# Expert-in stage: routing laid between gate quads, gated one-hots on ScalarE, gates stored in 64-token halves

## The chip, the cores and the metric

The kernel runs on one core of a Trainium2 chip. The core has five engines that run side by side, each in the order of its own program, and meet through semaphores: TensorE (PE in the profile) multiplies matrices, VectorE (DVE), ScalarE (ACT) and GpSimd (POOL) work element by element, SyncE (SP) issues transfers. ScalarE and GpSimd issue transfers too. The metric is the device time of one execution in microseconds; three runs of the kernel before gave 5035.25, 5035.61 and 5037.48 us, median 5035.61 us.

## The reference, cut to what matters

One inference step of a two-layer trunk on 128 context tokens and 512 sample tokens, 1024 channels. Each layer ends in a PEER mixer, and the change touches only that:

```python
def peer(h, wq, k1, k2, u_tab, v_tab):          # 8 heads, 128 keys per side, top 16, 16384 experts
    q = (x @ wq).reshape(t, PEER_HEADS, 2, PEER_DK)
    s1, s2 = einsum('thd,hnd->thn', q[:, :, 0], k1), einsum('thd,hnd->thn', q[:, :, 1], k2)
    v1, i1 = lax.top_k(s1, 16); v2, i2 = lax.top_k(s2, 16)
    cand = v1[..., :, None] + v2[..., None, :]   # 256 sums per head
    sv, si = lax.top_k(cand, 16)                 # the 16 best; expert = i1 * 128 + i2
    gates = softmax(sv)
    act = gelu(einsum('phkd,pd->phk', u_tab[eidx], x))
    return einsum('phk,phkd->pd', gates * act, v_tab[eidx])
```

## The kernel before

The stage `experts_in_stage` (L466) runs once per layer. For the 512 sample tokens it computes gelu(U h) for all 16384 experts: 128 blocks `b` of 128 experts, each block 24 matmuls of 128x128 by 128x512 (L578; three products of split float32 numbers, eight chunks of channels). A block's weights are loaded by SP (`load`, L527), cast by ScalarE to the high part (`split_hi`, L601), and VectorE makes the low part (`split_lo`, L665). ScalarE applies Gelu from PSUM (L625) and stores the block to `a_scratch` (L627).

Beside this the stage routes. The tokens go in tiles of 128: tile 0 is the context, tiles 1 to 4 the sample. For each tile TensorE makes 16 score products (L591, a score pass), ScalarE copies them out (L633), VectorE takes top 16 twice (`top16`, `route`), ScalarE makes the exponential (L636). For a sample tile the picks (first key, second key, gate; 128 per token) are transposed (L596) and copied to `tops` (L639). Then follow 32 gate quads, each for four tokens: VectorE makes one-hot rows of the second key for the four tokens in one instruction (L674), and for each token one of the first key times the gate (L677); TensorE multiplies the two (L565), which gives the token's 128x128 matrix of gates over all experts; ScalarE copies it from PSUM into `g` (L621). After a tile's last quad `g` is stored to `g_scratch` in four DMAs (L644). The next stage, expert-out, multiplies `g_scratch` and `a_scratch`.

The context tile takes no dense gates: its 128 x 128 picked rows are gathered by GpSimd (L657), one gather of 128 rows at a time into a ring of three, and VectorE takes a dot per gather (L763).

The order is written out by hand. Tile 0 has blocks 0 to 15, each sample tile 28 blocks (`PER`). `place(b)` (L507) gives a block's tile `k` and its place `r` in it: `r` 0 the score pass, 1 to 4 the first top 16, 5 to 8 the second, 9 to 11 the rest of the routing, 12 the transposes, 13 to 23 three gate quads per block, 24 to 27 the four stores. All buffers of the gates are double, of the weights triple, and the blocks have four PSUM banks.

Of the kernel before, what the change touches and what calls it, by code (L numbers as in the profile page):

```python
# [21 lines left out]
F32 = mybir.dt.float32  # L22
# [6 lines left out]
P = 128  # L29
# [436 lines left out]
def experts_in_stage(nc, m, tag, d, l, hi, lo, q_dram, a_dram, g_dram, x_dram, eidx, ew, eg):  # L466

    sm = Sems(nc, tag)
    raw_full, stored, row_full = ([sm(f"{x}{j}") for j in range(n)] for x, n in (("raw_full", 3), ("stored", 2), ("row_full", RING)))
# [4 lines left out]
    one1, one2, made, taken, steps, cand_used = (sm(x) for x in ("one1", "one2", "made", "taken", "steps", "cand_used"))  # L474
# [3 lines left out]
    with ExitStack() as es:  # L478
        sb = lambda n, shape, dt=F32: es.enter_context(nc.sbuf_tensor(tag + n, shape, dt))
        raw = sb("raw", [P, 3, D])  # L480
# [8 lines left out]
        keys = cand[:].rearrange("p h (n k) -> p (h n) k", k=P)  # L489
        rest = sb("rest", [P, 2, 2 * P])  # L490
        val, idx, idxf = sb("val", [P, NSC, TOPK]), sb("idx", [P, NSC, TOPK], U32), sb("idxf", [P, NSC, TOPK])
        sv, si = sb("sv", [P, PEER_HEADS, TOPK]), sb("si", [P, PEER_HEADS, TOPK], U32)
        pick = sb("pick", [P, 2, P], U32)
        pickf = rest[:, 0, :].rearrange("p (w n) -> p w n", w=2)
        rows = sb("rows", [P, 2, P])
        ex, gate = sb("ex", [P, PEER_HEADS, TOPK]), sb("gate", [P, PEER_HEADS, TOPK])
        den, rden = sb("den", [P, PEER_HEADS]), sb("rden", [P, PEER_HEADS])
        tops = sb("tops", [P, 3, P])
        oh1, oh2 = sb("oh1", [P, 2, QUAD, P]), sb("oh2", [P, 2, QUAD, P])
        g = sb("g", [P, P, P])  # L500
        ring = sb("ring", [P, RING, D])
        psums = [es.enter_context(nc.psum_tensor(f"{tag}ps{j}", [P, S_DEC], F32)) for j in range(4)]
# [3 lines left out]

        def place(b):  # L507

            k = 0 if b < PRE else 1 + (b - PRE) // PER
            return k, b - ROUTE[k]  # L510

        def quads(r):
            return range(QUADS * (r - FIRST_QUADS), min(QUADS * (r - FIRST_QUADS + 1), NQ)) if r >= FIRST_QUADS else range(0)

        dots = [[] for _ in range(P + 3)]
        n = 0
        for b in range(PRE, P):
            for _ in range(2 if place(b)[1] in (0, 12, 24, 26) else 1):
                dots[b].append(n)
                n += 1  # L520
        assert n == PAIRS, n

        @block.sync
        def _(sp):
            sp.dma_start(x_dram, m["xT"][:]).then_inc(spilled, 16)

            def load(b):  # L527
                if b >= 3:
                    sp.wait_ge(lo_done, b - 2)
                sp.dma_start(raw[:, b % 3], d["u"][l][b]).then_inc(raw_full[b % 3], 16)  # L530

            def load_scores(k):
                if k:
                    sp.wait_ge(cand_used, k)
                sp.dma_start(keys, d["keys"][l]).then_inc(keys_full, 16)
                if k:
                    sp.wait_ge(scored, k)
                else:
                    sp.wait_ge(spilled, 16)
                sp.dma_start(qt, q_dram[:, :, k * P:(k + 1) * P].rearrange("h p t -> p h t")).then_inc(q_full, 16)  # L540

            load(0)
            load_scores(0)
            load(1)
            for b in range(2, P):
                load(b)
                k, r = place(b)
                if r == 12 and k < DEC_TILES:
                    load_scores(k + 1)

        @block.tensor
        def _(pe):
# [5 lines left out]
            def quad(k, q):  # L558
                n = (k - 1) * NQ + q
                pe.wait_ge(one1, n + 1)  # L560
                pe.wait_ge(one2, n + 1)
                if n >= 2:
                    pe.wait_ge(taken, n - 1)
                for e in range(QUAD):
                    mm = nc.tensor.matmul(bank[q % 2][:, e, :], oh1[:, q % 2, e, :], oh2[:, q % 2, e, :], start=True, stop=True)  # L565
                mm.then_inc(made, 1)

            for b in range(P):
                k, r = place(b)
                todo = list(quads(r)) if k else []  # L570
                pe.wait_ge(lo_done, b + 1)
                if b >= 4:
                    pe.wait_ge(act_done, b - 3)
                for c in range(NC):
                    if todo and c in (1, 4, 7):
                        quad(k, todo.pop(0))
                    for n, (x, y) in enumerate(((whi, hi), (whi, lo), (wlo, hi))):
                        mm = nc.tensor.matmul(psums[b % 4][:], x[:, b % 3, c * P:(c + 1) * P], y[:, c, S_CTX:T],  # L578
                                              start=c == 0 and n == 0, stop=c == NC - 1 and n == 2)
                mm.then_inc(mm_done, 1)  # L580
                if r == 0:
                    pe.wait_ge(keys_full, 16 * (k + 1))
                    pe.wait_ge(q_full, 16 * (k + 1))
                    pe.wait_ge(h_taken, 2)
                    if k > 1:
                        pe.wait_ge(taken, (k - 1) * NQ)
                        pe.wait_ge(t_taken, k - 1)
                    if k:
                        pe.wait_ge(s_taken, 4 * k)
                    for h in range(NSC):  # L590
                        mm = nc.tensor.matmul(bank[h // 4][:, h % 4, :], qt[:, h, :], keys[:, h, :], start=True, stop=True)  # L591
                    mm.then_inc(scored, 1)
                if r == 12 and k:
                    pe.wait_ge(ready, k + 1)
                    for w, src in enumerate((rows[:, 0, :], rows[:, 1, :], gate[:].rearrange("p h k -> p (h k)"))):
                        mm = nc.tensor.transpose(bank[2][:, w, :], src, ident)  # L596
                    mm.then_inc(turned, 1)

        @block.scalar
        def _(act):  # L600
            def split_hi(b):  # L601
                act.wait_ge(raw_full[b % 3], 16 * (b // 3 + 1))
                if b >= 3:
                    act.wait_ge(mm_done, b - 2)
                nc.scalar.copy(whi[:, b % 3, :], raw[:, b % 3, :]).then_inc(hi_done, 1)

            split_hi(0)
            act.wait_ge(h_turned, 1)
# [3 lines left out]
            split_hi(1)  # L612
            for b in range(P):
                k, r = place(b)
                if b + 2 < P:
                    split_hi(b + 2)
                if r == FIRST_QUADS and k > 1:
                    act.wait_ge(g_stored, (k - 1) * (16 * STORES))
                for q in quads(r) if k else ():
                    act.wait_ge(made, (k - 1) * NQ + q + 1)  # L620
                    nc.scalar.copy(g[:, :, q * QUAD:(q + 1) * QUAD].rearrange("p i t -> p t i"), bank[q % 2][:]).then_inc(taken, 1)  # L621
                act.wait_ge(mm_done, b + 1)
                if b >= 2:
                    act.wait_ge(stored[b % 2], 16 * (b // 2))
                nc.scalar.activation(a_out[:, b % 2, :], psums[b % 4][:], ACT.Gelu_apprx_tanh).then_inc(act_done, 1)  # L625
                act.wait_ge(act_done, b + 1)
                act.dma_start(a_dram[b], a_out[:, b % 2]).then_inc(stored[b % 2], 16)  # L627
                if r == 0:
                    act.wait_ge(scored, k + 1)
                    if k:  # L630
                        act.wait_ge(ready, k)
                    for j in range(4):
                        nc.scalar.copy(sc[:, j * 512:(j + 1) * 512], bank[j][:].rearrange("p a b -> p (a b)")).then_inc(s_taken, 1)  # L633
                if r == 9:
                    act.wait_ge(exp_ready, k + 1)
                    nc.scalar.activation(ex[:], ex[:], ACT.Exp).then_inc(exp_done, 1)  # L636
                if r == 12 and k:
                    act.wait_ge(turned, k)
                    nc.scalar.copy(tops[:], bank[2][:, 0:3, :]).then_inc(t_taken, 1)  # L639
                if k and r >= PER - STORES:  # L640
                    act.wait_ge(taken, k * NQ)
                    i0 = (r - PER + STORES) * (P // STORES)
                    i1 = i0 + P // STORES
                    act.dma_start(g_dram[i0:i1, :, (k - 1) * P:k * P].rearrange("i p t -> p i t"), g[:, i0:i1]).then_inc(g_stored, 16)  # L644
# [4 lines left out]
            act.wait_ge(g_stored, 16 * STORES * DEC_TILES)  # L649
# [11 lines left out]
        def _(dve):  # L661
# [3 lines left out]
            def split_lo(b):  # L665
                dve.wait_ge(hi_done, b + 1)
                v.tensor_tensor(wlo[:, b % 3, :], raw[:, b % 3, :], whi[:, b % 3, :].bitcast(F32), ALU.subtract).then_inc(lo_done, 1)  # L667

            def one_hots(k, q):

                j, n, t0 = q % 2, (k - 1) * NQ + q, q * QUAD
                if n >= 2:
                    dve.wait_ge(made, n - 1)
                v.tensor_tensor(oh1[:, j], iota.unsqueeze(1).to_broadcast([P, QUAD, P]),  # L674
                                tops[:, 1, t0:t0 + QUAD].unsqueeze(2).to_broadcast([P, QUAD, P]), ALU.is_equal).then_inc(one1, 1)
                for e in range(QUAD):
                    last = v.tensor_scalar(oh2[:, j, e, :], iota, tops[:, 0, t0 + e:t0 + e + 1], tops[:, 2, t0 + e:t0 + e + 1],  # L677
# [1156 lines left out]
```

## Time and profile before

| what | us |
|---|---|
| median of three runs | 5035.61 |
| the profiled execution | 5031.5 |
| its span, first to last instruction | 5029.7 |
| TensorE busy | 4327.7 (86%) |
| VectorE busy | 3500.4 (70%) |
| ScalarE busy | 1431.3 (28%) |
| GpSimd busy | 1512.1 (30%) |

The mean granted clock of TensorE over the span is 0.935 of full speed. The two expert-in stages begin at 1152.2 and 3256.8 us of the span and end where the loads of expert-out begin, at 2172.9 and 4277.7. In the profile a tile has its layer and stage in front of its name: `p0u` is expert-in of layer 0, so `p0ups` are the PSUM banks of its blocks, `p0uwhi` and `p0uwlo` the weight parts, `p0uoh` the one-hots, `p0ubank` the PSUM of scores and quads, `p0ug` the gates. "Idle before" is the time an engine stood still just ahead of an instruction, and the name behind the arrow is what it waited for. Consecutive instructions overlap on an engine, so a count times a mean can be more than the busy time. ACTq and SPq are the issue of DMAs by ScalarE and SyncE.

### The profile page before, as it was taken

To read this page: it belongs to the slowest core of one execution; us is meant where nothing else is said; L and a number is where in the kernel's file an instruction comes from. 1 tells how busy PE (TensorE), PEld (TensorE's weight loads), DVE (VectorE), ACT (ScalarE), POOL (GpSimd) and SP (SyncE) were. 2 spreads that over 40 slices of the span, in tenths; PEclk is the share of its full clock that TensorE was granted. 3 is DMA by queue.
4 is the path that set the end of the run, shared out by engine and by line. 5 is a ranking of instruction groups with operands and counts; after the bars stand their busy time and mean duration, and the time that the engine had idled before them with its cause. 6 is when DMAs were issued, how large, how long until landed. Compare 5 with 4: busy or idle time off the path is not lost. (4 is left out here: it accounts for less than half of the span.)

```text
span 5029.7 us, 57753 instructions
## 1 busy us (share of the span) xinstructions
PE 4327.7 (86%) x21725; PEld 3581.8 (71%) x21725; DVE 3500.4 (70%) x5910; ACT 1431.3 (28%) x1806; POOL 1512.1 (30%) x844
## 2 busy tenths in 40 slices
PE   4987888578898898979999955998898978899997
PEld 1951688577777776768888745977776767788886
DVE  2468565426869696858888733179696876788887
ACT  1230100122343342422222231233342424222222
POOL 0000111000212122257777600002212221677774
PEclk8988999789999999989999977999999989999999
DMA  3235100124675757598888601355757666888885
GB/s 124 67 124 195 51 1 1 34 101 168 209 231 195 231 194 238 174 316 289 291 291 289 229 19 50 129 179 197 230 195 240 204 229 201 311 287 291 291 292 176
DMA packets 435029, 951.03 MB, mean 189 GB/s; under 512 B 32608, under 2 KB 185440, under 8 KB 429408
## 3 DMA queue, kind: packets, MB, share of 16 engines
q1 hardware_dynamic: 188000, 534.59, 31.9%
q0 software_dynamic: 73728, 268.47, 15.3%
q10 hardware_dynamic: 173056, 144.72, 8.6%
q8 instruction: 151, 2.47, 0.2%
q14 instruction: 94, 0.77, 0.0%
HBM read 794.56 MB, written 153.09 MB: 188 GB/s over the span
## 5 line engine op out<-in xcount | busy, mean ns | idle before, releaser
L578 PE MATMUL p1ups<-hi,p1uwhi 128*128 128x512 f32 x1024 | 429.5, 419 | 96.1 <-DVE p1uwlo L667 95.9
L578 PE MATMUL p0ups<-hi,p0uwhi 128*128 128x512 f32 x1024 | 429.0, 419 | 95.6 <-DVE p0uwlo L667 95.5
L657 POOL DMA_INDIRECT p1uring<-in_urows,p1eidx x128 | 186.5, 1457 | 924.8 <-DVE p1ew L763 692.1
L657 POOL DMA_INDIRECT p0uring<-in_urows,p0eidx x128 | 184.9, 1445 | 927.1 <-DVE p0ew L763 694.5
L877 PE MATMUL p1vps<-p1vwhi,p1vvhi 128*128 128x512 f32 x1024 | 399.4, 390 | 32.3 <-DVE p1vwlo L841 32.3
L877 PE MATMUL p0vps<-p0vwhi,p0vvhi 128*128 128x512 f32 x1024 | 399.7, 390 | 30.0 <-DVE p0vwlo L841 30.0
L823 POOL TENSOR_TENSOR p1vvlo<-p1vraw,p1vvhi 128x1024 fp32r<-128x1024 f32 x128 | 360.9, 2820 | 190.5 <-ACT p1vvhi L809 190.4
L823 POOL TENSOR_TENSOR p0vvlo<-p0vraw,p0vvhi 128x1024 fp32r<-128x1024 f32 x128 | 355.6, 2778 | 196.1 <-ACT p0vvhi L809 196.1
L578 PE MATMUL p1ups<-lo,p1uwhi 128*128 128x512 f32 x1024 | 410.9, 401 | 0.0
L578 PE MATMUL p1ups<-hi,p1uwlo 128*128 128x512 f32 x1024 | 410.2, 401 | 0.0
L578 PE MATMUL p0ups<-hi,p0uwlo 128*128 128x512 f32 x1024 | 410.1, 400 | 0.0
L578 PE MATMUL p0ups<-lo,p0uwhi 128*128 128x512 f32 x1024 | 410.0, 400 | 0.0
L877 PE MATMUL p0vps<-p0vwlo,p0vvhi 128*128 128x512 f32 x1024 | 399.4, 390 | 0.0
L877 PE MATMUL p0vps<-p0vwhi,p0vvlo 128*128 128x512 f32 x1024 | 399.3, 390 | 0.0
L877 PE MATMUL p1vps<-p1vwlo,p1vvhi 128*128 128x512 f32 x1024 | 399.3, 390 | 0.0
L877 PE MATMUL p1vps<-p1vwhi,p1vvlo 128*128 128x512 f32 x1024 | 399.3, 390 | 0.0
L578 PEld LDWEIGHTS p1ups<-hi,p1uwhi 128*128 128x128 f32 x1024 | 199.8, 195 | 149.7 <-DVE p1uwlo L667 112.9
L578 PEld LDWEIGHTS p0ups<-hi,p0uwhi 128*128 128x128 f32 x1024 | 199.7, 195 | 149.2 <-DVE p0uwlo L667 112.8
L834 DVE TENSOR_TENSOR p1vw<-p1vga 128x512 f32<-128x512 f32 x128 | 291.4, 2277 | 18.6 <-DMA p1vga<-a_scratch 18.6
L834 DVE TENSOR_TENSOR p0vw<-p0vga 128x512 f32<-128x512 f32 x128 | 278.2, 2173 | 19.7 <-DMA p0vga<-a_scratch 19.7
L809 ACT CAST p1vvhi<-p1vraw 128x1024 fp32r<-128x1024 f32 x128 | 134.6, 1052 | 500.8 <-PE p1vps L877 487.0
L809 ACT CAST p0vvhi<-p0vraw 128x1024 fp32r<-128x1024 f32 x128 | 134.7, 1052 | 495.3 <-PE p0vps L877 481.3
(473 smaller groups left out, 10505.6 us busy)
## 6 DMA issues: line engine op xcount, KB each, us to landing
p0uraw<-in_u SPq DMA_DIRECT2D x128, 512.0 KB, 4.8
p0vraw<-in_vrows SPq DMA_DIRECT2D x128, 512.0 KB, 4.3
p1uraw<-in_u SPq DMA_DIRECT2D x128, 512.0 KB, 4.6
p1vraw<-in_vrows SPq DMA_DIRECT2D x128, 512.0 KB, 4.4
slab<-in_ada_w SPq DMA_DIRECT2D x24, 2048.0 KB, 8.5
a_scratch<-p0ua_out ACTq DMA_DIRECT2D x128, 256.0 KB, 4.1
g_scratch<-p0ug ACTq DMA_DIRECT2D x16, 2048.0 KB, 13.9
p0vga<-g_scratch SPq DMA_DIRECT2D x128, 256.0 KB, 4.3
```

The costliest lines, as they stand in the source:

```text
L578: mm = nc.tensor.matmul(psums[b % 4][:], x[:, b % 3, c * P:(c + 1) * P], y[:, c, S_CTX:T], start=c == 0 and n == 0, stop=c == NC - 1 and n ...
L657: nc.gpsimd.indirect_dma_start(out=ring[:, n % RING, :], out_offset=None, in_=table, in_offset=bass.IndirectOffsetOnAxis(ap=eidx[:, n:n + ...
L809: nc.scalar.copy(vhi[:, s % 3, :], raw[:, s % 3, :]).then_inc(v_hi, 1)
L823: nc.gpsimd.tensor_tensor(vlo[:, s % 3, :], raw[:, s % 3, :], vhi[:, s % 3, :].bitcast(F32), ALU.subtract).then_inc(v_lo, 1)
L834: v.tensor_tensor(w[:, s % 3, :], ga[:, s % 3, 0, :], ga[:, s % 3, 1, :], ALU.mult).then_inc(w_ready, 1)
L877: mm = nc.tensor.matmul(psums[c][:], x[:, s % 3, c * P:(c + 1) * P], y[:, s % 3, :], start=s == 0 and n == 0, stop=s == P - 1 and n == 2)
```

## The change

Only the expert-in stage is changed, in both layers.

- **The order.** Three plans replace `place`. Score passes come after blocks 1, 15, 32, 55 and 78 (`SCORES`). The routing is cut into 21 tasks; those of tiles 0 and 1 are laid over 12 and 11 blocks, those of the others over 17. Gate quads of the four sample tiles fill windows of 23 blocks that begin at blocks 32, 55, 78 and 101 (`WINDOWS`), one or two quads per block. So in a window the quads of one tile stand beside the routing of the next. The dots begin at block 32 and come in pairs from block 96.
- **The gated one-hots.** VectorE keeps the plain one-hots. ScalarE makes the gated ones in two steps per token: Abs(first key - i) over i = 0 to 127, then Relu(gate - gate x distance), which is the gate where the distance is 0 and nothing elsewhere. `tops` gets a fourth plane with the negated gates. One-hot buffers are triple, and the distances run two quads ahead, the Relu one.
- **The stores.** `g` is two buffers of 64 tokens. After every 16 quads one half is stored in four DMAs of 1 MB, one per block, whose runs in memory are 64 floats where they were 128.
- **Room.** Weights are loaded into two buffers where there were three, blocks have two PSUM banks where there were four, and the quads get two banks of their own. Some routing tiles share space.
- **ScalarE's order in a block.** Gelu of the block before, cast of the block two ahead, store of the block before, then routing copies, a gate store if one is due, and the quads.

```diff
+def quad_plan():
+    plan = [[] for _ in range(P)]
+    for k, w in enumerate(WINDOWS):
+        for q in range(NQ):
+            plan[w + q * WIN // NQ].append(k * NQ + q)
+    return plan
...
+    for k, s in enumerate(SCORES):
+        span = (12, 11)[k] if k < 2 else WIN - 6
+        for i in range(n_tasks):
+            plan[s + 2 + i * span // n_tasks].append((k, i))
...
-        raw = sb("raw", [P, 3, D])
+        raw = sb("raw", [P, 2, D])
...
-        g = sb("g", [P, P, P])
+        g = [sb(f"g{j}", [P, P, HALF_TOK]) for j in range(2)]
...
-                if b >= 4:
-                    pe.wait_ge(act_done, b - 3)
+                if b >= 2:
+                    pe.wait_ge(act_done, b - 1)
                 for c in range(NC):
-                    if todo and c in (1, 4, 7):
-                        quad(k, todo.pop(0))
+                    if todo and c in (2, 6):
+                        quad(todo.pop(0))
...
+            def distances(n):
+                if n < NQUADS:
+                    k, t0 = n // NQ, n % NQ * QUAD
+                    if n % NQ == 0:
+                        act.wait_ge(t_taken, 2 * (k + 1))
+                    if n >= 3:
+                        act.wait_ge(made, n - 2)
+                    for e in range(QUAD):
+                        last = nc.scalar.activation(oh2[:, n % 3, e, :], iota, ACT.Abs, bias=tops[:, k % 2, 0, t0 + e:t0 + e + 1], scale=-1.0)
+                    last.then_inc(far, 1)
+            def gated_one_hots(n):
+                if n < NQUADS:
+                    k, t0 = n // NQ, n % NQ * QUAD
+                    act.wait_ge(far, n + 1)
+                    for e in range(QUAD):
+                        last = nc.scalar.activation(oh2[:, n % 3, e, :], oh2[:, n % 3, e, :], ACT.Relu,
+                                                    bias=tops[:, k % 2, 2, t0 + e:t0 + e + 1], scale=tops[:, k % 2, 3, t0 + e:t0 + e + 1])
+                    last.then_inc(one2, 1)
...
+            def store_half(h, s):
+                i0, t0 = s * (P // STORES), h * HALF_TOK
+                act.wait_ge(taken, (h + 1) * HALF_QUADS)
+                act.dma_start(g_dram[i0:i0 + P // STORES, :, t0:t0 + HALF_TOK].rearrange("i p t -> p i t"),
+                              g[h % 2][:, i0:i0 + P // STORES]).then_inc(g_stored, 16)
...
+                for h, s in halves_due[:1]:
+                    store_half(h, s)
+                del halves_due[:1]
+                for n in quads[b]:
+                    distances(n + 2)
+                    gated_one_hots(n + 1)
+                    take(n)
+                    if n % HALF_QUADS == HALF_QUADS - 1:
+                        halves_due += [(n // HALF_QUADS, s) for s in range(STORES)]
...
-                for e in range(QUAD):
-                    last = v.tensor_scalar(oh2[:, j, e, :], iota, tops[:, 0, t0 + e:t0 + e + 1], tops[:, 2, t0 + e:t0 + e + 1],
-                                           ALU.is_equal, ALU.mult)
-                last.then_inc(one2, 1)
```

On ScalarE, before, from the last quads of tile 1 to its first gate store (L621 the gate copies, L625 Gelu, L627 its store, L605 the cast, L644 the gate stores):

```order
L621 COPY p0ug<-p0ubank 128x4x128 x2
L625 ACTIVATE p0ua_out<-p0ups 128x512
L627 DMA a_scratch<-p0ua_out 128x512
L605 CAST p0uwhi<-p0uraw 128x1024
L625 ACTIVATE p0ua_out<-p0ups 128x512
L627 DMA a_scratch<-p0ua_out 128x512
L644 DMA g_scratch<-p0ug 128x32x128
```

The gate stores stand behind all quads of the tile. The same place in the changed program, the first gate stores of tile 1 (L638 Abs, L646 Relu, L655 the gate copy, L660 the gate store, L667 Gelu, L628 the cast, L671 the store of the block):

```order
L667 ACTIVATE p0ua_out<-p0ups 128x512
L628 CAST p0uwhi<-p0uraw 128x1024
L671 DMA a_scratch<-p0ua_out 128x512
L660 DMA g_scratch<-p0ug 128x32x64
L638 ACTIVATE p0uoh<-mats,p0utops 128x128 x4
L646 ACTIVATE p0uoh<-p0uoh,p0utops 128x128 x4
L655 COPY p0ug<-p0upair 128x4x128
L667 ACTIVATE p0ua_out<-p0ups 128x512
L628 CAST p0uwhi<-p0uraw 128x1024
L671 DMA a_scratch<-p0ua_out 128x512
L660 DMA g_scratch<-p0ug 128x32x64
```

Each gate store now has quads behind it, with eight small activations each. On VectorE, before, from the last step of a routing into the quads (L740 the gates, L763 the dot in two parts, L667 the low part, L674 and L677 the one-hots):

```order
L740 TENSOR_TENSOR p0ugate<-p0uex,p0urden 128x128
L763 ISA p0uring,p0ew<-p0uring,xT 128x1024
L763 ISA p0ew 128x1
L667 TENSOR_TENSOR p0uwlo<-p0uraw,p0uwhi 128x1024
L763 ISA p0uring,p0ew<-p0uring,xT 128x1024
L763 ISA p0ew 128x1
L763 ISA p0uring,p0ew<-p0uring,xT 128x1024
L763 ISA p0ew 128x1
L674 TENSOR_TENSOR p0uoh<-mats,p0utops 128x512
L677 TENSOR_SCALAR p0uoh<-mats,p0utops 128x128 x4
L667 TENSOR_TENSOR p0uwlo<-p0uraw,p0uwhi 128x1024
```

Routing and quads stood one behind the other. In the changed program one block of a window on VectorE (L741 the low part, L750 the plain one-hots, L757 to L768 one task of the routing, L844 the dot):

```order
L741 TENSOR_TENSOR p0uwlo<-p0uraw,p0uwhi 128x1024
L750 TENSOR_TENSOR p0uoh<-mats,p0utops 128x512 x2
L757 MAX p0uval<-xT 128x8 x2
L760 MAX_INDEX p0ucand<-p0uval,xT 128x8 x2
L762 MATCH_REPLACE p0urest<-p0uval,xT 128x128 x2
L765 MAX p0uval<-p0urest 128x8 x2
L768 MAX_INDEX p0ucand<-p0uval,p0urest 128x8 x2
L844 ISA p0uring,p0ew<-p0uring,xT 128x1024
L844 ISA p0ew 128x1
```

The four gated one-hots per quad are gone from it, and the routing of the next tile stands between the plain ones.

## Rows read from the trace of the kernel before

**Rows 1.** Busy time by stretch; stretch and length, engines' busy (instructions), PE clock, DMA share, GB/s.

```profile
1152.20:2172.90 1020.70, 886.88 (x4300) 736.64 (x4300) 788.57 (x2061) 365.63 (x427) 184.92 (x128) 0.94 0.65 211
3256.80:4277.70 1020.90, 886.47 (x4298) 735.76 (x4296) 788.40 (x2061) 365.46 (x427) 186.45 (x128) 0.94 0.64 211
1452.00:1580.00 128.00, 104.52 (x443) 82.87 (x441) 89.21 (x251) 32.39 (x42) 24.88 (x17) 0.93 0.76 255
```

**Rows 2.** Waits in the first expert-in stage: who, for whom, total us, times, longest.

```profile
PE p0ups L578 <- DVE p0uwlo L667: 95.5, 40, 11.1
```

**Rows 3.** Groups in the same stage: line, engine, operation, shapes, count | busy us, mean ns.

```profile
L667 DVE TENSOR_TENSOR p0uwlo<-p0uraw,p0uwhi 128x1024 fp32r<-128x1024 f32 x128 | 156.1, 1220 | 131.6 <-ACT p0uwhi L605 131.4
L763 DVE CUSTOM_DVE_ANT_0 p0uring<-p0uring,xT 128x1024 f32<-128x1024 f32 x128 | 154.4, 1216 | 2.1 <-DMA p0uring<-in_urows,p0eidx 1.2 <-DVE p0urest L730 0.7
L677 DVE TENSOR_SCALAR p0uoh<-mats,p0utops 128x128 f32<-128x128 f32 x512 | 142.3, 348 | 0.0
...
L621 ACT COPY p0ug<-p0ubank 128x512 f32<-128x512 f32 x128 | 139.6, 1090 | 161.9 <-PE p0ubank L565 161.9
...
L605 ACT CAST p0uwhi<-p0uraw 128x1024 fp32r<-128x1024 f32 x128 | 134.5, 1051 | 159.9 <-DMA p0uraw<-in_u 47.3 <-ACT p0ua_out L625 46.5 <-PE p0ups L578 44.0
L674 DVE TENSOR_TENSOR p0uoh<-mats,p0utops 128x512 f32<-128x512 f32 x128 | 88.5, 692 | 31.5 <-PE p0ubank L565 23.3
L625 ACT ACTIVATE p0ua_out<-p0ups 128x512 f32<-128x512 f32 x128 | 78.3, 612 | 275.7 <-PE p0ups L578 269.2 <-issue 6.4
...
L591 PE MATMUL p0ubank<-p0ucand,xT 128*128 128x128 f32 x160 | 18.7, 275 | 0.0
...
L633 ACT COPY xT<-p0ubank 128x512 f32<-128x512 f32 x20 | 10.3, 599 | 33.4 <-issue 27.5 <-PE p0ubank L591 5.9
```

**Rows 4.** Gelu of each block: count, ns, first and last start; timeline: start, length us.

```profile
L625 ACT ACTIVATE p0ua_out<-p0ups x128: 587/598/652, 1174.8 to 2154.6; 128x512 f32<-128x512 f32 x128
...
1387.91 0.64 ACT L625 ACTIVATE p0ua_out<-p0ups 128x512 f32<-128x512 f32 x1
...
1396.12 0.64 ACT L625 ACTIVATE p0ua_out<-p0ups 128x512 f32<-128x512 f32 x1
...
1452.53 0.60 ACT L625 ACTIVATE p0ua_out<-p0ups 128x512 f32<-128x512 f32 x1 [1.63 <-PE p0ups L578]
...
1457.97 0.60 ACT L625 ACTIVATE p0ua_out<-p0ups 128x512 f32<-128x512 f32 x1 [3.34 <-PE p0ups L578]
```

**Rows 5.** Timeline of TensorE, the first matmul of two blocks.

```profile
1306.43 0.50 PE L578 MATMUL p0ups<-hi,p0uwhi 128*128 128x512 f32 x1 [2.00 <-DVE p0uwlo L667]
...
1510.01 0.80 PE L578 MATMUL p0ups<-hi,p0uwhi 128*128 128x512 f32 x1 [10.93 <-DVE p0uwlo L667]
```

**Rows 6.** Timeline of ScalarE's queue, DMA issues around the first gate stores.

```profile
1458.96 0.45 ACTq L644 DMA_DIRECT2D g_scratch<-p0ug  x1
...
1464.04 4.31 ACTq L627 DMA_DIRECT2D a_scratch<-p0ua_out  x1
1468.38 1.05 ACTq L644 DMA_DIRECT2D g_scratch<-p0ug  x1
...
1471.11 8.84 ACTq L627 DMA_DIRECT2D a_scratch<-p0ua_out  x1
```

**Rows 7.** Groups of ScalarE over the whole program.

```profile
L636 ACT ACT_TABLE_LOAD x10 | 12.8, 1283 | 3.9 <-ACT p1ua_out L625 2.0 <-ACT p0ua_out L625 1.9
...
L1182 ACT ACTIVATE zc<-acc 128x128 f32<-128x128 f32 x4 | 1.2, 296 | 0.0
```

**Rows 8.** Timeline of ScalarE, two small operations back to back.

```profile
556.24 0.20 ACT L1397 ACTIVATE dl_kd<-dl_kd 128x8 f32<-128x8 f32 x1
556.34 0.20 ACT L1397 ACTIVATE dl_eg<-dl_eg 128x8 f32<-128x8 f32 x1
```

**Rows 9.** DMA totals of 2137 to 2172 us, gate stores almost alone.

```profile
DMA packets 17169, 9.98 MB, mean 285 GB/s; under 512 B 144, under 2 KB 16528, under 8 KB 17168
```

**Rows 10.** DMA totals of 1458 to 1501 us, gate stores beside loads.

```profile
DMA packets 18308, 14.96 MB, mean 348 GB/s; under 512 B 295, under 2 KB 16414, under 8 KB 18307
```

More of the change, by code:

```diff
@@ L505, in experts_in_stage @@
         block = es.enter_context(nc.Block())
[L507 to L521, printed above, removed]
+        quads, routes, dots = quad_plan(), route_plan(21), dot_plan()
         @block.sync
@@ L542, in _ @@
             load(0)
-            load_scores(0)
             load(1)
+            load_keys(0)
+            load_q(0)
             for b in range(2, P):
                 load(b)
-                k, r = place(b)
-                if r == 12 and k < DEC_TILES:
-                    load_scores(k + 1)
+                for k in range(1, DEC_TILES + 1):
+                    if b == SCORES[k - 1] + 6:
+                        load_q(k)
+                    if b == SCORES[k] - (0 if k < 3 else 3):
+                        load_keys(k)
         @block.tensor
@@ L556, in _, with quad @@
             mm.then_inc(h_turned, 1)
[L558 to L559 removed]
+            def quad(n):
                 pe.wait_ge(one1, n + 1)
@@ L593, in _ @@
[L593 to L597, printed above, removed]
+                for k in range(DEC_TILES + 1):
+                    if b == SCORES[k]:
+                        pe.wait_ge(keys_full, 16 * (k + 1))
+                        pe.wait_ge(q_full, 16 * (k + 1))
+                        pe.wait_ge(h_taken, 2)
+                        if k > 1:
+                            pe.wait_ge(t_taken, 2 * (k - 1))
+                        if k:
+                            pe.wait_ge(s_taken, 4 * k)
+                        for h in range(NSC):
+                            mm = nc.tensor.matmul(bank[h // 4][:, h % 4, :], qt[:, h, :], keys[:, h, :], start=True, stop=True)
+                        mm.then_inc(scored, 1)
+                    if k and b == WINDOWS[k - 1] - 4:
+                        pe.wait_ge(ready, k + 1)
+                        for w, src in enumerate((rows[:, 0, :], rows[:, 1, :], gate[:].rearrange("p h k -> p (h k)"))):
+                            mm = nc.tensor.transpose(bank[2][:, w, :], src, ident)
+                        mm.then_inc(turned, 1)
@@ L611, in _ @@
                 nc.scalar.copy(hrow[:, j * 512:(j + 1) * 512], bank[j][:].rearrange("p a b -> p (a b)")).then_inc(h_taken, 1)
-            split_hi(1)
-            for b in range(P):
-                k, r = place(b)
+            halves_due = []
+            for b in range(P + 1):
+                if b:
+                    finish(b - 1)
                 if b + 2 < P:
                     split_hi(b + 2)
[L617 to L634, printed above, removed]
@@ new lines, in _ @@
+                if b:
+                    store(b - 1)
+                if b == P:
+                    break
+                for k in range(DEC_TILES + 1):
+                    if b == SCORES[k] + 1:
+                        act.wait_ge(scored, k + 1)
+                        if k:
+                            act.wait_ge(ready, k)
+                        for j in range(4):
+                            nc.scalar.copy(sc[:, j * 512:(j + 1) * 512], bank[j][:].rearrange("p a b -> p (a b)")).then_inc(s_taken, 1)
@@ L645, in _ @@
+            assert not halves_due
             act.wait_ge(dot_done, PAIRS)
```

243 lines of the change are left out of this document (138 added, 105 removed).

## The prediction

> **What bounds the kernel now.** I read the busy time by stretch first, then the waits, the groups by line, the timelines of the engines and last the DMA totals. The change lies in the stage that runs once per layer, expert-in; its two runs take 1020.7 and 1020.9 us of the span [rows 1], so each term below counts twice. TensorE is busy 887 us of the 1021, and the rest is mostly one wait: the low part of the split weights from VectorE, 95.5 us in 40 waits [rows 2]. The waits are not spread out. In a stretch with routing and the start of the next tile (1452 to 1580 us) TensorE works 104.5 of 128 us at a granted clock of 0.93 of 2.4 GHz [rows 1]. Two things make it wait there. The routing fills VectorE, so a block's first matmul waits some 2.0 us [rows 5]. And at the tile's boundary one block waits 10.9 us [rows 5], behind ScalarE: after a gate store is issued at 1458.96, the next DMA that ScalarE issues, the small store of the Gelu output, holds the queue 4.31 us, and the one behind the second gate store 8.84 us [rows 6]. ScalarE does nothing else in that time, and the weight split of a coming block stands behind it.
>
> **The change, part by part.** *Pace of TensorE.* A block without gate quads takes 1457.97 - 1452.53 = 5.44 us, one with three 8.21 us [rows 4], so a quad costs 0.92 us. A score pass takes 18.7/5 = 3.7 us [rows 3]. A window of the changed kernel is 23 blocks with 32 quads and one score pass: 23 x 5.44 + 32 x 0.92 + 3.7, and 0.6 for three transposes, makes 158.9 us, or 6.9 per block.
>
> *VectorE.* It loses the 512 gated one-hots, 142.3 us per stage. What stays per block is the split, 1.22, and one dot, 1.22, and per quad 0.69 [rows 3]. Routing is the rest of its busy time: (788.6 - 156.1 - 154.4 - 142.3 - 88.5)/5 = 49.5 us per tile [rows 1, 3]; I take 55, with a tenth for the gaps between dependent steps, as an estimate. A window then costs it 23 x 2.44 + 32 x 0.69 + 55 = 133 us, less than TensorE's 159. So the stall of [rows 2] goes inside the windows, and the question is what is late next. Before the windows two routings stand in 12 and 11 plain blocks; the second needs 55 + 11 x 1.22 = 68.4 against 59.8 us, and beyond one block of slack some 3 us show.
>
> *ScalarE.* Here the work arrives. It keeps per block a Gelu, 0.61, a cast, 1.05 [rows 3], and the issue of a store, up to 0.45 [rows 6]: 2.1 us. Per quad it keeps a copy of 1.09 [rows 3], 1.0 with the overlap of back-to-back work, and gets four Abs and four Relu of 128 x 128 with per-partition bias, the Relu with a per-partition scale too. The trace has no such ScalarE operation. The bounds: a plain 128 x 128 activation takes 296 ns [rows 7] and small ones follow each other 0.1 us before the end of the one ahead [rows 8], so 0.20 us is the low end; the same work on VectorE, with two per-partition operands, takes 348 ns [rows 3]. I take the high end, 0.35, since that row is the one with the same operands: eight make 2.8 us, a quad 3.8. A window then costs ScalarE 32 x 3.8 = 121.6, 23 x 2.1 = 48.3, score copies 10.3/5 = 2.1, an exponential with two table loads of 1.28 [rows 7] 2.9, two copies of the picks 0.8, eight gate-store issues at 0.75 (between 0.45 and 1.05 [rows 6]) 6.0, and 1.7 waiting for the score pass: 183 us, 8.0 per block. That is above TensorE's 159, so ScalarE, which issues in order, sets the pace: behind its small operations stand the next Gelu, the next split and the next gate copy, and TensorE waits for all three.
>
> *The rule on this.* The Trainium skill, page "ScalarE: Activation LUTs", section "What ACT_TABLE_LOAD costs", says that each per-partition pointer operand adds about 93 ns to an activation and that activations back to back overlap by about as much. No row before the change shows a pointer operand on ScalarE; the overlap agrees with [rows 8]. By it (an estimate) an Abs costs 0.29 and a Relu 0.38 us, a quad's eight 2.7, and the sum below would come out at 4920 us.
>
> *Gate stores.* A tile's gates went out as four DMAs of 2 MB in runs of 512 bytes, now as eight of 1 MB in runs of 256. The number of runs per DMA, 4096, is the same, and there are twice as many DMAs. Alone the old stores moved 285 GB/s [rows 9], 7.4 us each. The new one takes 3.7 us if bytes set its time and 7.4 if runs do; no row has a shorter run. Between the two I take 5.5, as neither is nearer. Beside it move per block the weight tile, the gathered rows and the Gelu output, 1.31 MB, at the mixed rate of 348 GB/s [rows 10] 3.8 us. The same sum for the old burst gives 29.4 + 18.9 = 48.3 us for what took 43, so I scale by 0.89: (5.5 + 3.8) x 0.89 = 8.3 us per store. One store is issued per block of 8.0, so ScalarE's queue is held about 0.3 us in each of 32 blocks, 10 us per stage; by bytes nothing, by runs (9.9) 62 us.
>
> *Other edits.* Two weight buffers instead of three: a load may be issued when its block minus two is split, and is needed two blocks later, some 11 us at this pace; nothing, and if that cover is gone the 47 us or so that ScalarE's casts already lose to loads would grow. Two PSUM buffers for the blocks instead of four: the Gelu of the block before last has to be done, one block of slack; nothing while ScalarE is less than a block late. SP's key and query loads are issued three blocks ahead of their score pass; nothing. Dots start at block 32 and come in pairs from 96, after the last routing; nothing.
>
> *The sum.* The first Gelu starts at 1174.8 and the last at 2154.6, 22.6 us into the stage and 18.3 before its end [rows 1, 4]. Now: 22.6, 31 blocks at 5.44 = 168.6, two score passes 7.5, 3 of late routing: 201.7 us. Four windows at 183.3: 733. Four plain blocks: 21.8. The end: the last gate store is half as long and is issued a block earlier, so that about the 5.5 of a store and the small store behind it remain; I take 8 in place of 18.3, an estimate. With 10 for the stores: 975 us, 46 less than 1020.8, 91 in two layers. The profiled execution took 5031.5 us (span 5029.7 and 1.8 around it), 4.1 under the median 5035.6: 5031.5 - 91 + 4 = 4945 us.
>
> **The rivals.** *A, the small operations pipeline at 0.20 us.* Then ScalarE needs 145 us per window, TensorE bounds at 159 and 2 of waits, and a stage is 201.7 + 644 + 21.8 + 8 = 876, plus up to 40 from stores that are now longer (8.3) than a block (7.0): 876 to 916, that is 4745 to 4826 us. For it: [rows 8]; against it: those rows have no per-partition operands.
>
> *B, slower: the 256-byte runs hold ScalarE's queue.* The place is the small store issued one block after each gate store, which today already waits 4.3 to 8.8 us [rows 6]. The point from which it decides is a lone store of 7.4 us, equal cost per run: 9.9 us per burst block, 62 us per stage, and the gain is spent (1027 us). At a run a quarter dearer than today's it is (9.2 + 3.8) x 0.89 = 11.5, 114 us, a stage of 1079 and 5150 us; at twice the cost 16.4, 271 us, and 5470. For it: the DMA engines are already saturated in a burst (348 GB/s) [rows 10], there are eight bursts instead of four, and ScalarE now has work behind the held queue. Against it: a run twice as short should not cost more. The Trainium skill, page "DMA: Bandwidth & Descriptors", section "Specifications", says that below 512 bytes the engines do a read-modify-write; no run here shows it, and it is the twofold case.
>
> *C, equal cost per run with everything else as forecast:* 1027 us per stage, 5048 us, no change within what can be told.
>
> **How the numbers follow.** Forecast 0.46, its own range 4850 to 5020 (a quad between 0.3 and 0.38 per small operation, stores between bytes and runs). A 0.23, B 0.24, C 0.07. The range reaches into A's middle and to the lower edge of B: 4770 to 5130. A measurement tells about 0.2% (10 us) from no change. Faster: forecast, A and a little of C, 0.70; within it 0.05; slower 0.25.
>
> **What would show it.** In the changed profile: Abs and Relu groups on ScalarE at 0.3 to 0.4 us mean; ScalarE busy near 700 us per stage; TensorE's first matmul and its quads waiting for ScalarE instead of VectorE; a window of 23 blocks near 183 us. Wrong, to A: windows of 160 us with VectorE and ScalarE both waiting for TensorE. Wrong, to B: small-store issues of 5 us and more after each of 32 gate stores, and gate stores that land after more than 15 us. If TensorE still waits for VectorE's split without ScalarE ahead of it, the price of routing was wrong.

## The result and the profile after

The changed kernel takes 4817.77 us (median of four runs, 4811.11 to 4818.53) against 5035.86 on the same chip: a ratio of 0.9564 [0.9547, 0.958], 218 us less. The forecast was 4945 us. The direction was right and the gain more than twice what was forecast. The time lies in rival A's range, but not for rival A's reason.

The profiled execution (span 4816.1 us) by stretch: the two expert-in stages, then the parts of the first, which are the start up to the Gelu of block 31, the four windows of 23 blocks, and the rest. Columns as in [rows 1].

```profile
1154.50:2067.80 913.30, 857.97 (x4300) 724.09 (x4300) 652.37 (x1549) 685.47 (x1455) 164.78 (x128) 0.97 0.74 236
3152.30:4062.50 910.20, 858.42 (x4295) 724.80 (x4294) 652.05 (x1549) 685.65 (x1455) 164.31 (x128) 0.97 0.74 236
...
1154.50:1362.00 207.50, 194.99 (x869) 162.06 (x870) 150.83 (x451) 68.14 (x97) 3.71 (x3) 0.94 0.53 181
1362.00:1527.70 165.70, 160.80 (x844) 137.17 (x843) 127.69 (x308) 155.25 (x343) 29.73 (x23) 0.99 0.68 218
1527.70:1697.10 169.40, 162.30 (x844) 137.86 (x843) 127.78 (x308) 155.44 (x344) 28.98 (x23) 0.98 0.78 241
1697.10:1861.40 164.30, 159.38 (x844) 135.79 (x843) 133.50 (x317) 155.28 (x343) 37.85 (x27) 1.00 0.79 244
1861.40:2034.90 173.50, 158.76 (x809) 133.55 (x809) 100.10 (x147) 146.18 (x322) 58.91 (x46) 0.97 0.91 294
2034.90:2067.80 32.90, 21.74 (x96) 17.66 (x95) 12.48 (x19) 5.17 (x8) 5.60 (x6) 0.88 1.01 293
```

The first stage lost 107.4 us, and nearly all of the gain is there and in its twin. Read a window's row: TensorE is busy 159 to 162 of 164 to 174 us, ScalarE 155, VectorE 128. TensorE bounds. Its waits in the stage fall from 133.8 us (length less busy time, [rows 1]) to 55.3, and its busy time, for the same matmuls, from 886.9 to 858.0: 78.5 and 28.9 us of the gain.

What TensorE still waits for (total us, times, longest); the 95.5 us behind VectorE's split [rows 2] are 12.5 now, and the largest wait is that of a gate quad:

```profile
PE p0upair L589 <- issue: 24.4, 12, 7.7
PE p0ups L601 <- DVE p0uwlo L741: 12.5, 3, 6.7
PE p0upair L589 <- DVE p0uoh L750: 7.3, 5, 2.2
```

The groups of ScalarE that the forecast priced (count | busy us, mean ns | idle before):

```profile
L646 ACT ACTIVATE p0uoh<-p0uoh,p0utops 128x128 f32<-128x128 f32 x512 | 210.6, 487 | 0.0
L638 ACT ACTIVATE p0uoh<-mats,p0utops 128x128 f32<-128x128 f32 x512 | 163.6, 396 | 32.9 <-issue 31.3 <-PE p0upair L589 1.5
L655 ACT COPY p0ug<-p0upair 128x512 f32<-128x512 f32 x128 | 135.7, 1061 | 0.7 <-PE p0upair L589 0.7
L628 ACT CAST p0uwhi<-p0uraw 128x1024 fp32r<-128x1024 f32 x128 | 133.1, 1040 | 31.4 <-DMA p0uraw<-in_u 31.4
```

The timeline of ScalarE shows how they follow each other (start, length; "x4" spans four operations; ACTq is the DMA issue):

```profile
1404.26 1.26 ACT L638 ACTIVATE p0uoh<-mats,p0utops 128x128 f32<-128x128 f32 x4
1405.43 1.64 ACT L646 ACTIVATE p0uoh<-p0uoh,p0utops 128x128 f32<-128x128 f32 x4
1406.97 1.03 ACT L655 COPY p0ug<-p0upair 128x512 f32<-128x512 f32 x1
1407.81 0.62 ACT L667 ACTIVATE p0ua_out<-p0ups 128x512 f32<-128x512 f32 x1
1408.33 1.03 ACT L628 CAST p0uwhi<-p0uraw 128x1024 fp32r<-128x1024 f32 x1
1408.45 0.33 ACTq L671 DMA_DIRECT2D a_scratch<-p0ua_out  x1
```

From start to start four Abs take 1.17 us and four Relu 1.54: 0.29 and 0.39 each, though one alone shows 0.40 and 0.49. Then 0.84 for the copy, 0.52 for the Gelu and, to the next Abs (1409.26), 0.93 for the cast. The store's issue begins 0.12 us into the cast and is over before it: it costs ScalarE no time.

Behind a gate store the same issue is held, as in [rows 6]:

```profile
1464.83 2.13 ACTq L671 DMA_DIRECT2D a_scratch<-p0ua_out  x1
1467.01 0.45 ACTq L660 DMA_DIRECT2D g_scratch<-p0ug  x1
1467.50 1.28 ACT L638 ACTIVATE p0uoh<-mats,p0utops 128x128 f32<-128x128 f32 x4 [1.76 <-issue]
```

ScalarE stands 1.76 us, and the quads behind it reach TensorE late.

### The profile page after: what moved, and what is told of

Same layout as the page of the kernel before. It is cut to its first block and busy times, and to the rows that moved or that the text cites. A ratio compares the mean times of both kernels' runs of the same rounds, so it can differ in the third digit from the quotient of the medians.

```text
span 4816.1 us, 58865 instructions
## 1 busy us (share of the span) xinstructions
PE 4273.7 (89%) x21725; PEld 3559.7 (74%) x21725; DVE 3226.9 (67%) x4886; ACT 2070.7 (43%) x3862; POOL 1482.4 (31%) x844
## 3 DMA queue, kind: packets, MB, share of 16 engines
q10 hardware_dynamic: 304640, 144.73, 10.6%
## 5 line engine op out<-in xcount | busy, mean ns | idle before, releaser
L601 PE MATMUL p1ups<-hi,p1uwhi 128*128 128x512 f32 x1024 | 417.2, 407 | 13.4 <-DVE p1uwlo L741 13.4
L731 POOL DMA_INDIRECT p0uring<-in_urows,p0eidx x128 | 164.8, 1287 | 857.7 <-DVE p0ew L844 617.9
L601 PE MATMUL p0ups<-hi,p0uwhi 128*128 128x512 f32 x1024 | 417.3, 408 | 12.5 <-DVE p0uwlo L741 12.5
L731 POOL DMA_INDIRECT p1uring<-in_urows,p1eidx x128 | 164.3, 1284 | 856.3 <-DVE p1ew L844 615.9
L904 POOL TENSOR_TENSOR p0vvlo<-p0vraw,p0vvhi 128x1024 fp32r<-128x1024 f32 x128 | 365.3, 2854 | 162.7 <-ACT p0vvhi L890 162.7
L741 DVE TENSOR_TENSOR p0uwlo<-p0uraw,p0uwhi 128x1024 fp32r<-128x1024 f32 x128 | 156.4, 1222 | 237.7 <-ACT p0uwhi L628 237.2
L741 DVE TENSOR_TENSOR p1uwlo<-p1uraw,p1uwhi 128x1024 fp32r<-128x1024 f32 x128 | 156.4, 1222 | 231.9 <-ACT p1uwhi L628 231.3
L915 DVE TENSOR_TENSOR p1vw<-p1vga 128x512 f32<-128x512 f32 x128 | 301.7, 2357 | 12.0 <-DMA p1vga<-a_scratch 12.0
L915 DVE TENSOR_TENSOR p0vw<-p0vga 128x512 f32<-128x512 f32 x128 | 292.3, 2284 | 11.8 <-DMA p0vga<-a_scratch 11.8
```

Source lines behind the costliest of these rows:

```text
L601: mm = nc.tensor.matmul(psums[b % 2][:], x[:, b % 3, c * P:(c + 1) * P], y[:, c, S_CTX:T], start=c == 0 and n == 0, stop=c == NC - 1 and n ...
L731: nc.gpsimd.indirect_dma_start(out=ring[:, n % RING, :], out_offset=None, in_=table, in_offset=bass.IndirectOffsetOnAxis(ap=eidx[:, n:n + ...
L741: v.tensor_tensor(wlo[:, b % 3, :], raw[:, b % 2, :], whi[:, b % 3, :].bitcast(F32), ALU.subtract).then_inc(lo_done, 1)
L904: nc.gpsimd.tensor_tensor(vlo[:, s % 3, :], raw[:, s % 3, :], vhi[:, s % 3, :].bitcast(F32), ALU.subtract).then_inc(v_lo, 1)
L915: v.tensor_tensor(w[:, s % 3, :], ga[:, s % 3, 0, :], ga[:, s % 3, 1, :], ALU.mult).then_inc(w_ready, 1)
```

## The experiments

Theory 1: TensorE bounds a window at 159 to 162 us; ScalarE needs 155, because an issue that stands behind running work costs nothing and neighbours overlap; what is above the floor comes from issues held behind gate stores. Theory 2: ScalarE sets the pace, as I forecast. Each ratio is to the kernel before, so 0.9564 is the changed kernel; one thousandth is 5 us, and an interval is about 8 us to each side.

**A second issue per store.**

```
-  act.dma_start(a_dram[b], a_out[:, b % 2]).then_inc(stored[b % 2], 16)
+  for p0 in (0, P // 2):
+      act.dma_start(a_dram[b, p0:p0 + P // 2], a_out[p0:p0 + P // 2, b % 2]).then_inc(...)
```

> The changed kernel with the Gelu output of a block stored by two DMAs of 64 partitions each instead of one, in the same place behind the weight cast. Theory 1 (TensorE bounds, ScalarE's arithmetic takes 155 us of a window of 23 blocks, and an issue that stands behind a cast runs beside it and costs nothing): a second issue of 0.33 us still fits into the 0.8 us that are left of the cast, so 4818 us, within 15. Theory 2 (ScalarE sets the pace, and each issue is ScalarE time, as my forecast counted it): 0.33 us in the 92 blocks of the windows of two stages, 61 us, up to 0.45 in all 128 blocks, 115 us: 4879 to 4933.

0.9641 [0.9625, 0.9657], 39 us more: neither number. The timeline tells why:

```profile
1389.61 1.04 ACT L628 CAST p0uwhi<-p0uraw 128x1024 fp32r<-128x1024 f32 x1
1389.74 1.10 ACTq L672 DMA_DIRECT2D a_scratch<-p0ua_out  x2
1390.89 1.28 ACT L638 ACTIVATE p0uoh<-mats,p0utops 128x128 f32<-128x128 f32 x4 [0.24 <-issue]
```

Two issues of 64 partitions take 1.10 us, not twice 0.33. They outlast the cast by 0.2, and ScalarE is idle for 0.24 where Abs used to start 0.1 early. What fits under the cast is free, what sticks out is paid. Theory 1 holds for the first issue; its price for the second, 0.33 us, was wrong.

**The store directly behind the Gelu**, as the kernel before has it.

```
+  if b: store(b - 1)
   if b + 2 < P: split_hi(b + 2)
-  if b: store(b - 1)
```

> The changed kernel with the store of a block's Gelu output issued directly behind the Gelu, ahead of the next weight cast. Theory 1 (an issue costs nothing only where it stands behind other work that doesn't feed it): the issue now waits for the Gelu's end and stands alone, 0.4 to 0.8 us per block, so that a window costs ScalarE 164 to 173 us instead of 155 against the 166 to 173 that it takes, and the held issues behind gate stores lose the cast that covered 1 us of each: 4830 to 4900. Theory 2 (an issue costs the same wherever it stands): nothing, 4818 within 10.

0.9642 [0.9624, 0.9661], 39 us more, as theory 1 has it. The issue waits for the Gelu's end, and the cast for the issue:

```profile
1394.77 0.62 ACT L667 ACTIVATE p0ua_out<-p0ups 128x512 f32<-128x512 f32 x1
1395.42 0.33 ACTq L671 DMA_DIRECT2D a_scratch<-p0ua_out  x1
1395.85 1.05 ACT L628 CAST p0uwhi<-p0uraw 128x1024 fp32r<-128x1024 f32 x1 [0.45 <-ACT p0ua_out L667]
```

So 0.45 us idle and the overlap of two neighbours lost per block, about 0.55 x 23 = 13 us per window. The kernel before, with the store in this place, shows the same idle time:

```profile
1388.59 0.33 ACTq L627 DMA_DIRECT2D a_scratch<-p0ua_out  x1
1389.01 1.05 ACT L605 CAST p0uwhi<-p0uraw 128x1024 fp32r<-128x1024 f32 x1 [0.45 <-ACT p0ua_out L625]
```

My price for the issue was right for this place, and the change moved it from there. The issues held behind gate stores stop ScalarE for about as long as in the changed kernel (29.6 us per stage ahead of casts, 31.3 ahead of Abs), so they are not the reason.

**More work for ScalarE**: one, then three, idle Abs per quad.

```
+  nc.scalar.activation(idle[:], iota, ACT.Abs, bias=iota[:, 0:1], scale=-1.0)
```

> The changed kernel with one more Abs of 128 x 128 with a pointer bias per quad on ScalarE, into a spare tile that nobody reads: about 0.29 us, 9.3 per window of 32 quads. Theory 1 (TensorE bounds, ScalarE has some 7 us of a window free beside 155 of work and 4 to 5 of held issues): 2 to 3 us show per window, 4818 to 4850. Theory 2 (ScalarE sets the pace): all of it shows, 9.3 x 4 windows x 2 stages = 74 us, 4892.

> The changed kernel with three more such Abs per quad: 0.87 us, 28 per window, which brings ScalarE to the 183 us per window that my forecast gave it. Theory 1: ScalarE now sets the pace; of the 28 us the first 7 or 8 fill what was free, 19 to 20 show per window, some 155 in all: 4970 (4930 to 5010). Theory 2: all shows, 223 us, 5041.

One: 0.9594 [0.9578, 0.961], 15 us of the 74 that it puts on ScalarE, as theory 1 has it. Three: 0.9779 [0.9763, 0.9796], 108 of 223. The first two windows with three more (columns as above):

```profile
1362.28:1542.70 180.42, 165.63 (x851) 137.08 (x850) 128.11 (x308) 180.34 (x441) 28.20 (x23) 0.99 0.63 200
1542.70:1723.40 180.70, 164.56 (x845) 135.92 (x844) 128.18 (x308) 180.62 (x441) 26.19 (x23) 0.99 0.73 226
```

(They run from the Gelu of block 31 to that of block 54, and from there to that of block 77.) ScalarE is busy for 180.3 of 180.4 us: the Gelu stores of 23 blocks and the gate stores are issued in that time and cost nothing that can be seen. Now ScalarE sets the pace, with the work that I had forecast for the change itself. The time is below theory 1's range (4922 for 4930 to 5010): with longer blocks the issues over 1 us fall from 58.7 us per stage to 27.7, so more of a window was free than I took.

**The parts of the change.** The gated one-hots back on VectorE, the order, the late issue and the half tiles kept:

```
-  nc.scalar.activation(oh2[:, n % 3, e, :], iota, ACT.Abs, ...)
-  nc.scalar.activation(oh2[:, n % 3, e, :], oh2[:, n % 3, e, :], ACT.Relu, ...)
+  v.tensor_scalar(oh2[:, n % 3, e, :], iota, ..., ALU.is_equal, ALU.mult)
```

> The changed kernel with the gated one-hots back on VectorE (four 348 ns operations per quad behind the plain ones), so that of the change the even order, the late store issue and the half-tile gate stores are left. VectorE's window is then 127.7 + 32 x 4 x 0.278 = 163 us of work against TensorE's 159 to 162, ScalarE's 155 - 87 = 68. Theory 1 (the even order brings the gain, and moving the one-hots only keeps VectorE off the limit): 0 to 8 us per window, 4818 to 4885. Theory 2 (the move to ScalarE brings the gain): more than half of the 218 us is lost, over 4925.

0.9646 [0.963, 0.9662], 41 us more: theory 1, and 177 of the 218 us stay. Two windows:

```profile
1364.70:1540.50 175.80, 164.62 (x845) 139.44 (x844) 160.51 (x439) 75.77 (x87) 34.46 (x23) 0.97 0.66 206
1540.50:1716.30 175.80, 164.79 (x844) 138.94 (x844) 159.85 (x436) 75.43 (x88) 34.92 (x24) 0.97 0.77 232
```

VectorE works 160 of 176 us, where it works 128 in the changed kernel, and TensorE's waits on quads grow from 31.7 us to 38.0. But its waits for VectorE's split stay at 12.4 us, though VectorE has its one-hots again: the 95.5 us of [rows 2] went with the order and the edits beside it, not with the work taken from VectorE. In the last window, where no routing stands beside the quads, this run is the faster one, 160.8 us against 173.5 in the first stage.

The other way round, the kernel before with its one-hots on ScalarE (three quads to a block):

```
   for q in quads(r) if k else ():
+      if q == 0: gated(k, 0)
+      gated(k, q + 1)          # four Abs, four Relu
       act.wait_ge(made, (k - 1) * NQ + q + 1)
-  v.tensor_scalar(oh2[:, j, e, :], iota, ..., ALU.is_equal, ALU.mult)
```

> The kernel before with its gated one-hots made on ScalarE by the same Abs and Relu, everything else (three quads to a block, routing and quads in stretches of their own, whole-tile gates) as before. In the blocks with three quads ScalarE needs 3 x (1.18 + 1.55 + 0.85) + 1.5 = 12.2 us and more against TensorE's 8.2. Theory 1 (the one-hots on ScalarE pay only where the quads are spread evenly): 4 us and more in 10.7 blocks of 4 tiles of 2 stages, 340 us slower, less 0 to 20 from a VectorE that is free earlier: 5330 to 5420. Theory 2 (VectorE's relief is the gain): faster than before, 4850 to 4990.

1.0735 [1.0717, 1.0753], 370 us slower. TensorE still waits 99.6 us per stage for the split, although VectorE makes no gated one-hots. A block with three quads takes 13.08 us, the distance of these two Gelus, against 8.21 [rows 4]:

```profile
1400.36 0.62 ACT L647 ACTIVATE p0ua_out<-p0ups 128x512 f32<-128x512 f32 x1
...
1413.44 0.62 ACT L647 ACTIVATE p0ua_out<-p0ups 128x512 f32<-128x512 f32 x1
```

One whole gate tile in place of two halves:

```
-  if n % HALF_QUADS == 0 and h >= 2: act.wait_ge(g_stored, 16 * STORES * (h - 1))
+  if n % NQ == 0 and k:              act.wait_ge(g_stored, 16 * STORES * k)
```

> The changed kernel with one gate buffer for a whole tile again: four 2 MB stores in runs of 512 bytes, all issued in the block after the tile's last quad, and the first gate copy of the next tile waits until they have landed. Theory 1 (an even order without gaps between tiles needs the second half buffer): at each of three boundaries ScalarE stands still for the four stores, 4 x 7.1 us less one block, and the end of the stage waits as long, so some 22 us x 4 per stage, 175 in all: 4990 (4930 to 5050), nearly the whole gain spent. Theory 2 (TensorE's two quads and a block of lead hide it): 4818 to 4860.

0.9843 [0.9828, 0.9858], 140 us more: theory 1, somewhat below its middle. The three windows with a boundary take 190 us (Gelu to Gelu), and TensorE's wait is long and rare:

```profile
PE p0upair L589 <- issue: 73.2, 7, 25.2
```

Two things come back together here, the single buffer and four issues in one block. At the three boundaries ScalarE stands 72.3 us behind held issues and 21.2 us until the stores have landed, so the larger part is that of the four issues.

To undo the one-hots, the half tiles or the store's place costs 41, 140 or 39 us, 220 together and thus all of the gain, though none of the three undoes the even order. The order alone, with all three undone, wasn't tried, so the gain can't be split into shares of its parts.

**The gate stores.** The same bytes in runs of 8 KB; this kernel leaves out the layout that expert-out reads:

```
-  act.dma_start(g_dram[i0:i0 + P // STORES, :, t0:t0 + HALF_TOK].rearrange("i p t -> p i t"), ...
+  act.dma_start(g_dram[j0:j0 + 4].rearrange("a (b c) t -> (a b) (c t)", c=4), ...
```

> The changed kernel with the gate stores of the same tiles and bytes laid into DRAM in runs of 8 KB per partition instead of 256 bytes; the gates then lie elsewhere than expert-out reads them. Theory 1 (the short runs hold ScalarE's queue: 58.7 us of long issues per stage, of which TensorE sees the 24 us of its waits on quads behind them): the long issues go, and 10 to 20 us per stage with them, 4778 to 4798. Theory 2 (bytes alone, or the holds lie beside other work): 4818 within 10.

0.9413 [0.9397, 0.9428], 76 us less, about twice what theory 1 had. The four windows:

```profile
1365.40:1526.40 161.00, 159.40 (x844) 135.80 (x843) 127.63 (x308) 154.94 (x344) 30.44 (x23) 1.00 0.66 225
1526.40:1687.20 160.80, 158.99 (x844) 135.99 (x843) 127.66 (x308) 155.14 (x343) 30.45 (x23) 1.00 0.74 253
1687.20:1849.60 162.40, 160.57 (x844) 137.14 (x844) 133.55 (x318) 155.32 (x343) 37.58 (x27) 0.99 0.71 248
1849.60:2004.40 154.80, 154.80 (x810) 132.27 (x809) 98.90 (x146) 146.22 (x322) 63.58 (x46) 1.00 0.92 329
```

They add up to 639.0 us against 673: this is TensorE's floor, which the forecast put at 158.9 per window. I had counted only the 24 us of visible waits. Of the 34 us, 26.4 are TensorE's idle time in the windows (31.7 and 5.2, length less busy time) and 7.5 its busy time for the same matmuls (641.2 and 633.8), for the granted clock falls behind some of the waits. In the changed kernel TensorE stood 2.69 us until 1476.97, and 7.66 us until 1983.66 (columns: stretch, length, busy time, PE clock, DMA share, GB/s):

```profile
1466.00:1474.00 8.00, 7.60 (x38) 1.00 1.15 343
1477.00:1480.00 3.00, 3.00 (x11) 0.51 0.62 238
1480.00:1484.00 4.00, 4.00 (x23) 1.00 0.60 196
...
1983.70:1988.00 4.30, 4.30 (x14) 0.50 0.29 111
```

Ahead of the wait 1.00 of 2.4 GHz, behind it 0.51, that is 1.2 GHz, for 3 us, then 1.00 again. A quad's eight matmuls take 2.04 us there, and 1.05 at 1482.08. Not every wait is followed by a fall: behind one of 2.42 us, until 1812.12, the clock stays at 1.00, while it falls behind one of 1.84 us in the next run. What decides it isn't shown.

The gate stores from SyncE's queue, with their layout as it was:

```
   for b in range(2, P):
       load(b)
+      if b in half_at: store_half(*half_at.pop(b))     # sp.dma_start for act.dma_start
```

> The changed kernel with the eight gate stores of a tile issued by SyncE's queue behind the weight load of four blocks on, one per block, instead of by ScalarE. Theory 1 (the small store behind a gate store holds ScalarE, and TensorE's waits on quads come from it): ScalarE is never held, and TensorE's 24 us of such waits per stage shrink to a few: 4780 to 4800. Theory 2 (whatever stands behind a gate store in a queue is held, here the weight load, which has one block of cover): the waits come back at the weight cast, 4818 to 4860.

0.9498 [0.948, 0.9516], 33 us less: no issue over 1 us is left on ScalarE, and the first three windows take 162.3, 163.4 and 161.0. That is theory 1. Theory 2's price was paid in part: the weight casts wait 51.6 us for their loads per stage instead of 31.4, and in the last window, still 171.5 us, that reaches TensorE twice, for 4.09 and 5.72 us. The second time, from the cast over VectorE's split to the one-hots of a quad:

```profile
1966.55 1.04 ACT L644 CAST p0uwhi<-p0uraw 128x1024 fp32r<-128x1024 f32 x1 [4.45 <-DMA p0uraw<-in_u]
...
1967.62 1.23 DVE L744 TENSOR_TENSOR p0uwlo<-p0uraw,p0uwhi 128x1024 fp32r<-128x1024 f32 x1 [5.49 <-ACT p0uwhi L644]
...
1970.41 2.05 PE L605 MATMUL p0upair<-p0uoh 128*128 128x128 f32 x8 [5.72 <-DVE p0uoh L753]
```

On top of that, the dots spread evenly, and then each half in eight stores of 0.5 MB:

```
-  for _ in range(2 if b >= P - (PAIRS - (P - W0)) else 1):
+  for _ in range((b + 1 - W0) * PAIRS // (P - W0) - (b - W0) * PAIRS // (P - W0)):
-  STORES = 4
+  STORES = 8
```

> Gate stores from SyncE's queue, and the 128 gathered dots spread evenly over the last 96 blocks, four to three blocks, in place of one per block and two from block 96 on. Theory 1 (in the last window two gathers, a weight tile and the stores of a block, over 7 us of transfers at 300 GB/s, are the limit; its 171.5 us stand against 161 to 163 of the others): the last window falls to 161 to 164, the others stay, 15 to 20 us in all: 4762 to 4767 (4755 to 4780). Theory 2 (the last window waits for something else): 4781 within 8.

> As the run before, with each half tile's gates in eight stores of 0.5 MB, one per block, in place of four of 1 MB. Theory 1 (what is left of waits in the windows comes from loads that stand behind a 1 MB store): 0 to 2 us per window, 4750 to 4765. Theory 2 (smaller stores only add issues, and the last ones of the stage stand at its end): no faster than the run before, up to 10 us slower.

The even dots give 0.9483 [0.9467, 0.95], no more than can be told from the run without them: the last window falls from 171.5 to 160.7, as theory 1 has it, but the others rise to 165 to 167, which it did not expect. The load was moved, not lost. With eight stores 0.9449 [0.9436, 0.9462], 4763 us, in theory 1's range: a version that beats the changed kernel by 58 us. Whether it needs the even dots wasn't tried.

## Why the prediction was wrong

**The step that failed** is "A window then costs ScalarE ... 183 us, 8.0 per block. That is above TensorE's 159, so ScalarE ... sets the pace". ScalarE takes 155. Of the 28 us between, 16.4 are DMA issues (23 at 0.45 and eight gate stores at 0.75), which I had read from [rows 6], in a kernel where the store stands alone behind its Gelu; the change puts it behind the next cast, a move that I did not price. The other 12 are mostly overlap, which I gave to the copies only: the cast takes 0.93 where I wrote 1.05, the Gelu 0.52 for 0.61, the copy 0.84 for 1.0. As the two engines stood 15% apart in the forecast, that error turned the bound round. One sign that I had named, ScalarE busy near 700 us per stage, came all the same (685), so it doesn't tell the two bounds apart; a window's length beside its busy times does.

**The small operations were priced right.** Eight take 2.71 us against 2.8. The Trainium skill, page "ScalarE: Activation LUTs", section "What ACT_TABLE_LOAD costs", gives about 93 ns per pointer operand and about as much overlap. The trace agrees: the Relu with two pointers is 91 ns longer than the Abs with one (487 and 396), and from start to start they take 0.39 and 0.29 us. Rival A's reason, 0.20 us each, is refuted; its consequence, a TensorE-bound stage of 876 to 916 us, is what came (913.3).

**The store's term was mis-sized.** Mechanism and place were right, the price was not: 10 us per stage forecast, 34 measured (673.0 less 639.0). The store itself is not dearer than I took. The queue of ScalarE, from the pages of before, after, long runs and SyncE (packets, MB, share of the 16 engines' span):

```profile
q10 hardware_dynamic: 173056, 144.72, 8.6%
```
```profile
q10 hardware_dynamic: 304640, 144.73, 10.6%
```
```profile
q10 hardware_dynamic: 50688, 144.73, 7.9%
```
```profile
q10 hardware_dynamic: 41472, 77.61, 4.3%
```

The last has no gate stores, so 10.6% x 4816 - 4.3% x 4779 = 305 us are theirs in the changed kernel, 4.8 per store of 1 MB, for the 5.5 that I chose between 3.7 and 7.4. In the kernel before it is 227 us, 7.1 per 2 MB; in 8 KB runs 169 us, 2.6 per 1 MB. A run of 256 bytes costs two thirds of one of 512 (4.8 against 7.1 for as many runs), so rivals B and C, at equal, a quarter more or double cost per run, are refuted; per byte the short runs cost a third more than 512 and 1.8 times 8 KB. The Trainium skill, page "DMA: Bandwidth & Descriptors", section "Specifications", has a read-modify-write below 512 bytes; the twofold cost that the forecast took for it did not come. What I sized wrongly was the block: 8.3 us of transfers against 8.0 of a ScalarE-paced block left 0.3, against the 7.0 of a TensorE-paced one 1.3, that is 42 us in 32 blocks; rival A had it so. And I gave the clock behind a wait no price, 7.5 of the 34.

**Point by point**, per stage: first Gelu at 22.6, came at 21.2; 31 blocks up to the Gelu of block 31 179.1, took 186.2, since two blocks still wait 2.8 and 3.0 us for VectorE and the clock is 0.94 there; windows without stores 733, 639 (with long runs); stores 10, 34; last four blocks 21.8, 24.9; the end 8, 8.0. 974.5 against 913.3. VectorE's window (133, measured 128) and TensorE's (158.9; the three with a score pass take 161.4 in the mean with long runs) were right. No wait of TensorE in the table after the change is put down to the two weight buffers or the two PSUM buffers of the blocks, as forecast; no run tries them alone.

## What to carry to other kernels

When work goes to another engine, add up that engine's time from start to start, and count a DMA issue only where nothing of its own runs ahead of it; if two engines then come within some 15%, the bound is open and both cases need a number. With the even order, the late store and the half tiles 177 of the 218 us came without moving any work between engines; the move of the one-hots alone made the kernel slower. Here stores in short runs cost 33 us more on the queue of an engine that others wait for than on SyncE's.

## What was not expected of the hardware

- An issue of 128 partitions takes 0.33 us on ScalarE's queue; of two issues of 64 partitions one behind the other the first takes 0.45 and the second 0.62 (medians). Whether the half size or the pair is the reason wasn't tried.
- A wait of 2.7 us of TensorE was followed by 3 us at half clock; behind others the clock stayed up. 28.9 of the 107.4 us that the stage gained are TensorE's busy time for the same matmuls, at a mean granted clock of 0.97 instead of 0.94.
